# Output projection by seven products: an earlier release of one PSUM bank, and one operand sum on GpSimd

## The edit

Three edits. The bank of P1 counts as free after the addition of B11's own product, not after those of T2 (VectorE makes the addition after it has waited for ScalarE's copy of the bank). The sum T4 of each quarter is made by GpSimd, which waits for the low half of B21 and for both halves of T2. On VectorE, the sum T3 moves one operand back: in the first quarter behind T1's low halves, in the others behind those of B21.

```diff
-FREED_BY = dict(P1="T2", P2="B21", P3="B22", P4="T4", P5="T2", P6="T2", P7="T3")
+FREED_BY = dict(P1="B11", P2="B21", P3="B22", P4="T4", P5="T2", P6="T2", P7="T3")
...
             for n in range(N_BR, N_WO):
                 split_low(n)
 
+            for q in range(WP - 1):
+                for h in range(2):
+                    c = slice(h * WK // 2, (h + 1) * WK // 2)
+                    a, b, out = [wo_raw[q % 2][SLOT[x]][:, c, :] for x in ("B21", "T2", "T4")]
+                    pool.wait_ge(op_lo, half_of(q, "B21", h) + 1)
+                    pool.wait_ge(op_sum, op_sum_at(q, "T2"))
+                    nc.gpsimd.tensor_tensor(out, a, b, ALU.subtract).then_inc(op_sum, 1)
...
             sum_of(0, "T1", "B12", "B11")
-            sum_of(0, "T3", "B12", "B22")
...
                 if q < WP - 1:
                     if name == "B11":
                         sum_of(q, "T1", "B12", "B11")
+                    if name == ("B21" if q else "T1"):
                         sum_of(q, "T3", "B12", "B22")
                     if name == "T3":
                         sum_of(q, "T2", "B22", "T1")
-                    if name == "B22":
-                        sum_of(q, "T4", "B21", "T2")
```

## The computation

```python
def merge_and_norm(x, attn, za, c, zc, gt, ln_conv_g, ln_conv_b, w_att_out, w_conv_out, w_o, ln_post_g, ln_post_b):
    ...
    mixed = gate[..., 0, :] * a_br + gate[..., 1, :] * c_br
    return layer_norm(DEEPNORM_ALPHA * x + mixed @ w_o, ln_post_g, ln_post_b)
```

## Where the time went without the edit

| | |
|---|---|
| time, median of 3 | 1498.96 us (1498.05 to 1499.08) |
| profiled execution: its time / its span | 1498.39 us / 1496.5 us |
| TensorE matmul busy (PE) | 1468.7 us, 98% |
| VectorE busy (DVE) | 866.8 us, 58% |
| ScalarE busy (ACT) | 960.1 us, 64% |
| GpSimd busy (POOL) | 585.3 us, 39% |
| matmuls of the output projection, line 2517, half_op | 1008, busy 118.1 us |
| idle of TensorE before them | 13.8 us, of that 11.5 us behind the additions of line 1991 |

### One profiled run, no edit

How to read it: one execution, slowest core, us unless ns; L and a number is a source line. 1 busy time by engine, 2 the same in 40 slices (tenths; PEclk the granted TensorE clock), 3 DMA queues, 4 the chain that set the end, 5 groups by cost and what they waited for, 6 DMA issues and landing times.

```text
span 1496.5 us, 30423 instructions
## 1 busy us (share of the span) xinstructions
PE 1468.7 (98%) x11774; PEld 1162.9 (78%) x11774; DVE 866.8 (58%) x1635; ACT 960.1 (64%) x1310; POOL 585.3 (39%) x582
## 2 busy tenths in 40 slices
PE   9999999999999999999999999999999999989897
PEld 9955677887777877777777777877777777778786
DVE  4244677762241010118888888595246678886778
ACT  5798756666564566567777766778866777543230
POOL 5344434333332344365555555775533343000000
PEclk9999999999999999999999999999999999999999
DMA  7334342332333545646666633333478865541213
GB/s 270 85 85 121 89 122 75 84 110 84 97 102 108 164 141 147 206 113 174 182 181 172 167 86 85 95 86 109 122 218 272 260 204 176 195 157 45 70 58 127
DMA packets 300560, 203.66 MB, mean 136 GB/s; under 512 B 11153, under 2 KB 285041, under 8 KB 299583
## 3 DMA queue, kind: packets, MB, share of 16 engines
q1 hardware_dynamic: 295271, 191.37, 44.5%
q10 hardware_dynamic: 5160, 10.48, 1.9%
HBM read 185.67 MB, written 16.87 MB: 135 GB/s over the span
## 4 chain that ended last, share of the span: by engine, by line
PE 87%; DVE 7%; ACT 3%; issue 1%; DMA 0%; POOL 0%; DVEq 0%; SPq 0%; ACTq 0%
PE ps L2116 61%; PE ps L2517 8%; PE ps L2494 7%; PE ps L2188 3%; PE ps L2527 2%; DVE tok L1899 1%; PE ps L2254 1%; PE ps L2383 1%; PE ps L2373 1%; DVE sums_tmp L1912 1%; DVE sample_tmp L1911 1%; DVE both_gates L1954 1%; ACT x L1130 1%; DVE y L1991 1%; PE ps L2342 1%
## 5 line engine op out<-in xcount | busy, mean ns | idle before, releaser
L2116 PE MATMUL ps<-x,whi 128*128 128x288 f16 (+2 forms) x4864 | 925.4, 290 | 0.0
L2116 PE MATMUL ps<-x,wlo 128*128 128x288 f16 (+2 forms) x2432 | 706.4, 290 | 0.0
L2116 PEld LDWEIGHTS ps<-x,whi 128*128 128x128 f16 x4864 | 471.5, 98 | 148.5 <-issue 8.4
L942 POOL TENSOR_TENSOR wlo<-scaled,whi 128x1024 f16<-128x1024 f32 x192 | 414.5, 2180 | 350.8 <-ACT whi L1075 350.8
L2116 PEld LDWEIGHTS ps<-x,wlo 128*128 128x128 f16 x2432 | 237.9, 98 | 71.0
L1060 ACT ACTIVATE few<-ps 128x1 f32<-128x1 f32 x80 | 13.6, 170 | 280.8 <-PE ps L2127 270.5
L1074 ACT ACTIVATE scaled<-raw,few 128x1024 f32<-128x1024 f32 x160 | 183.2, 1145 | 16.0 <-ACT tmp_gate L1224 7.2
L2494 PE MATMUL ps<-b,whi 128*128 128x288 f16 x1024 | 188.2, 286 | 0.0
L1075 ACT ACTIVATE whi<-raw,few 128x1024 f16<-128x1024 f32 x160 | 182.2, 1139 | 0.0
L1813 DVE SCALAR_TENSOR_TENSOR ps<-U,dwT,ps 128x512 f32<-128x512 f32 x232 | 175.2, 755 | 0.0
L1053 ACT ACTIVATE squares<-raw 128x2048 bf16<-128x2048 f32 x79 | 150.0, 1899 | 0.0
(11 more groups left out here) (337 smaller groups left out, 1688.1 us busy)
## 6 DMA issues: line engine op xcount, KB each, us to landing
raw<-in_w_in_dram SPq DMA_DIRECT2D x82, 1024.0 KB, 5.5
wo_raw<-in_w_o_dram SPq DMA_DIRECT2D x28, 1024.0 KB, 11.7
both_gates<-gates_dram SPq DMA_DIRECT2D x16, 576.0 KB, 6.9
early_w<-in_w_att_out_dram SPq DMA_DIRECT2D x16, 512.0 KB, 4.3
early_w<-in_w_conv_out_dram SPq DMA_DIRECT2D x16, 512.0 KB, 5.5
raw<-in_w_att_out_dram SPq DMA_DIRECT2D x16, 512.0 KB, 4.8
raw<-in_w_conv_out_dram SPq DMA_DIRECT2D x16, 512.0 KB, 6.1
gates_dram<-tmp_gate ACTq DMA_DIRECT2D x24, 288.0 KB, 2.1
```

Of the source, the lines that this page charges most:

```text
L942: ins = nc.gpsimd.tensor_tensor(wlo16[:, buf, c], scaled[:, c], whi16[:, buf, c], ALU.subtract)
L2116: ins = mm(ps[:, bank + half, 0:width], w[b][:, k, :], x16[:, k, x, t0 + half * width:t0 + (half + 1) * width], start=(k == 0 and m == 0), ...
```

## Timing with the edit

Change in run time: -1.2%.

| | before | after |
|---|---|---|
| time, median (lowest to highest) | 1499.02 us (1498.05 to 1499.9) | 1481.23 us (1480.93 to 1481.91) |
| profiled execution: span | 1496.5 us | 1479.2 us |

The ratio is 0.9882, with a 95% interval of 0.9865 to 0.9899: 17.8 us faster.

The account below looks back on a forecast made before the run. TensorE was taken to bound the kernel where the change acts. Savings of 17.9 us less 2.5 us coming back gave about 15.4 us: 1483.5 us predicted, between 1480.5 and 1488.0.

Parts of the forecast that it names:

- The two waits at the joints: At the joints between quarters, TensorE's first product waits for the T2 additions; both waits, 2 x 5.76 us, should go.
- The 0.64 us at the joint to the last quarter: At the joint to the last quarter, a further 0.64 us of TensorE's waiting should go.
- The slow restart behind each wait: First 24 matmuls after each 5.76 us wait, 4.70 and 4.55 us against 2.78; 1.92 + 1.77 us should go.
- The wait at T1 in the first quarter: T3 moves behind the low half of T1, so the 2.28 us wait for that half mostly disappears, about 2.1 us.
- What comes back because VectorE is now the engine just behind: TensorE held by VectorE, about 2 us once at T1 and about 0.5 us at later joints; 2.5 us lost.
- the gains themselves: Joint waits, slow restarts, the last joint and the first quarter's T1 wait together: 17.9 us saved, before losses.
- The 2 us at T1 of the second quarter: After the first joint, TensorE is held about 2 us at T1, once, because VectorE reaches T1 late.
- the very list of VectorE's work that the prediction gives: After the first joint, before T1: T2 additions, B21's halves, T3, the T4 addition and 3.60 us of row statistics.
- in the last quarter, not 0.5: At the later joints together, TensorE is held about 0.5 us by VectorE.
- T4 on GpSimd, given nothing: T4 costs GpSimd about 2.18 us a half; TensorE needs it only two products later, so no time is counted.
- The fear that GpSimd would be three times slower: GpSimd's sums beside VectorE make T4 some 6 us late in three quarters: 18 us back, about 1499 us; 0.03 slower.

## Review

### Why the prediction was right, and where its sizes were off

The main cause of the gain is the earlier release of one PSUM bank, that of B11's product P1: at a joint, the step from one quarter of the columns to the next, TensorE no longer waits for it. With that one line changed alone the kernel took 1482.79 us against 1499.33, 16.5 us less, where the whole change gained 17.8. With the bank left as it was and only the sums moved, it took 1493.21 us, 6.1 us less, and TensorE still waited 4.46 and 3.49 us at the two joints. The parts overlap: 16.5 and 6.1 us are more than 17.8, since an earlier sum only shortens a wait that the earlier bank takes away.

- **The two waits at the joints, predicted as 2 x 5.76 us: right.** From T1 to the next quarter's B11 the starts of TensorE's products in the traces show 5.93 and 5.92 us less. The 0.64 us at the joint to the last quarter went too, with 0.80 us less from T1 on. The bank's content had long been read: in the first quarter VectorE's addition of B11's product is the first of the four in the row below, at 1319.70 us, and the wait ended at 1339.85. What TensorE waited for were five additions that only stood later in VectorE's order. The row, from the timeline before:

```profile
1319.70 3.11 DVE L1991 SCALAR_TENSOR_TENSOR y<-ps,small,y 128x512 f32<-128x512 f32 x4 [0.52 <-ACT y L1523]
```

- **The slow restart behind each wait, predicted as 1.92 and 1.77 us: right.** The first 24 matmuls behind the two waits had taken 4.70 and 4.55 us, against 2.78 for 24 others. In the kernel before, the granted clock was 0.52 from 1340 to 1344 us and 0.58 from 1391.35 to 1395.7, against 1.00 just before the first wait and from 1345 on: near the lower of its two levels (1.2 of 2.4 GHz) behind a wait of 5.76 us. After, it is 1.00 through both places. The Trainium skill, "TensorE: Matmul & The Clock Gate", section "What's actually happening", says that idleness halves this clock and activity restores it; these two waits agree. With the bank freed late and the sums moved, shorter waits of 4.46 and 3.49 us had the restart too (5.20 and 4.25 us for 24 matmuls against 2.78), so a wait shortened that far kept this cost, and closing it took the cost away. The windows view, before and then after, with the granted clock third from the end:

```profile
1340.00:1344.00 4.00, 4.00 (x21) 2.87 (x20) 3.93 (x5) 0.00 (x0) 0.00 (x0) 0.52 0.03 12
1391.35:1395.70 4.35, 4.35 (x24) 3.22 (x25) 4.28 (x5) 0.00 (x0) 0.00 (x0) 0.58 0.05 17
```

```profile
1331.00:1338.00 7.00, 7.00 (x66) 6.27 (x65) 6.79 (x9) 2.30 (x2) 0.00 (x0) 1.00 1.10 348
1376.00:1383.00 7.00, 7.00 (x67) 6.28 (x65) 6.79 (x9) 2.30 (x2) 0.00 (x0) 1.00 0.99 317
```

- **The wait at T1 in the first quarter, predicted as about 2.1 us less: right**, 2.09 us. It comes from T3's new place. With the bank, T3's place and T4 on VectorE the kernel took 1481.45 us, only 1.3 us less than with the bank alone. The rest seems to be paid back one quarter later: in the traces TensorE did not wait at T1 of the second quarter with the bank alone, and waited 0.80 us there with T3 moved as well.
- **What comes back because VectorE is now the engine just behind, predicted as 2.5 us: too much.** By the starts of the products it was 1.2 us. This is the term that was mis-sized, and about 1.3 of the 2.3 us between 1483.5 and 1481.23; the gains themselves, forecast as 17.9 us, add up to 18.4 by the same starts. The 2 us at T1 of the second quarter were an estimate without a sum behind it. TensorE is held there by the very list of VectorE's work that the prediction gives, but for 0.81 us, not 2; the stretch over it is about 1.0 us longer than without. Later only 0.2 us is lost, in the last quarter, not 0.5. VectorE reached T1's low half at 1345.29 us; with 1.28 us for a half TensorE could start at 1346.6.
- **T4 on GpSimd, given nothing: right for the time, wrong for its rate.** With T4 put back on VectorE, the kernel took 1481.45 us against 1481.23 in another group of runs, and the ratios to the kernel before, 0.9879 and 0.9882, have intervals that overlap almost wholly. But GpSimd's sums took 2.85 us on average, not 2.18, and they slowed VectorE's low halves from 1.28 us to 3.39 at the worst. The fear that GpSimd would be three times slower did not come true, and T4 is needed late enough to hide what it lost: in the first quarter its second sum ends at 1316.0 us, and TensorE comes to T4 at about 1326.4.

So VectorE has no net relief from the sum that it gave away: it saves 7.3 us over three quarters and loses 10.4. It shows nowhere in the time, because the low halves that it delays, those of B22, are still ready when TensorE comes to them. In the first quarter this was close: GpSimd's sums run from 1310.37 to 1316.0 us, the two low halves end at 1313.8 and 1317.1, and TensorE begins with them at 1314.22 and 1317.71 without a wait, 0.4 and 0.6 us later.

```profile
1314.22 2.78 PE L2523 MATMUL ps<-half_op,tok 128*128 128x256 f16 x24
...
1317.71 2.78 PE L2523 MATMUL ps<-half_op,tok 128*128 128x256 f16 x24
```

### What to carry to other kernels

When an engine waits at a joint, ask whether the event it waits for is the last read of the buffer or only a later item in another engine's order; a release at the last true read can be a change of one line. Where such a wait also lowers TensorE's clock, see whether it can be closed and not only shortened: here waits of 4.46 and 3.49 us were followed by as slow a restart (5.20 and 4.25 us for 24 matmuls) as those of 5.76 (4.70 and 4.55 us). Before giving work to GpSimd, compare the durations of VectorE's neighbouring instructions before and after: the busy time that moved away may come back in them.

### What the runs showed of the hardware

GpSimd's subtraction and VectorE's low halves took turns. GpSimd's first two sums in the kernel after and the two low halves that VectorE made beside them, in the view of one line over a stretch (minimum, median and maximum ns, first and last start in us), VectorE and then GpSimd:

```profile
L1907 DVE SCALAR_TENSOR_TENSOR half_op<-wo_raw,small,half_op x2: 2564/2976/3387, 1311.2 to 1313.7; 128x1024 f16<-128x1024 f32 x2
```

```profile
L1035 POOL TENSOR_TENSOR wo_raw<-wo_raw,wo_raw x2: 2364/2860/3356, 1310.4 to 1312.7; 128x1024 f32<-128x1024 f32 x2
```

GpSimd's first sum runs from 1310.37 us for 2.36 us, to 1312.73. The low half that VectorE begins at 1311.25 lasts 2.56 us, to 1313.81: that is 1.08 us after GpSimd's end, a little less than the 1.28 us that it takes without GpSimd's sums beside it. GpSimd's second sum then takes 3.36 us, to 1316.0, as if it had waited for that half; and VectorE's second, from 1313.7, takes 3.39 us, again about 1.1 us past GpSimd's end. In the second quarter the pattern is the same (2.88 and 3.37 us on VectorE, 2.35 and 3.33 us on GpSimd). So the times fit engines that each wait for the whole instruction of the other, and not a shared lower rate. The Trainium skill, "SBUF — State Buffer", section "SBUF: two separate sides", says so for a VectorE instruction with two SBUF inputs beside a GpSimd instruction that reads SBUF: whichever starts first holds the shared ports for the whole instruction, and the other blocks. This trace agrees; both inputs of the low half lie in SBUF.

The same wait did not always cost the clock. Before T1 of the first quarter TensorE stood still for 2.28 us in the kernel before and for 2.29 us with the bank alone changed. Before, the next 72 matmuls took 8.03 us, at a granted clock of 1.00; with the bank alone they took 9.70 us in the profiled execution, at 0.59 from 1304 to 1308 us. That execution was the slowest of its four, 1484.04 us against 1482.58 to 1482.94. Why this wait fell on either side was not tried. The windows view, before and then with the bank alone:

```profile
1304.20:1308.00 3.80, 3.78 (x35) 3.40 (x36) 3.80 (x4) 3.80 (x3) 0.00 (x0) 1.00 1.09 350
```

```profile
1304.00:1308.00 4.00, 4.00 (x23) 3.00 (x24) 4.00 (x4) 3.86 (x3) 0.00 (x0) 0.59 1.10 349
```
